# Swapping the halves of a complex state: writes across partitions in place of products with a constant matrix

### Which function is being tuned?

```python
def _ssm_combine(left, right):
    a1r, a1i, b1r, b1i = left
    a2r, a2i, b2r, b2i = right
    ar = a2r * a1r - a2i * a1i
    ai = a2r * a1i + a2i * a1r
    br = a2r * b1r - a2i * b1i + b2r
    bi = a2r * b1i + a2i * b1r + b2i
    return (ar, ai, br, bi)

# in _s5_branch: 32 groups of 16 channels, 64 complex states each
_, _, s_re, s_im = lax.associative_scan(_ssm_combine, (a_re, a_im, bu_re, bu_im), axis=1)
y = (jnp.einsum('blgp,ghp->blgh', s_re, c_re) - jnp.einsum('blgp,ghp->blgh', s_im, c_im))
y = jax.nn.gelu(y.reshape(bsz, seq, D_SSM) + d_skip * uf)
y = y * jax.nn.sigmoid(y @ glu_w + glu_b)
```

### Which lines change?

ScalarE moves each quarter out of its accumulator three times: once straight, and once for each half onto the other 64 partitions of `crossed`. After the scan VectorE writes the product with the sines in two instructions of 64 partitions each, to the other half. The sign that the matrix held is put into the sine table, by a scale for each partition. `turn`, `finish_state` and the semaphores of `j_ps` go; the sum that finishes a state now stands inside `scan_quarter`. ScalarE's move of quarter q from 2 on waits for the finished state of quarter q-2, where it waited for its sine product.

```diff
-    c[:, TURN:TURN + P] = np.concatenate([-eye[:, h:], eye[:, :h]], 1)
+    c[:, SIGNED_TURN] = np.where(np.arange(P) < h, -6.2831845, 6.2831845)
...
-                def turn(n):
-
-                    kind, q = turns[n]
-                    if n >= 2:
-                        pe.wait_ge(j_used, n - 1)
-                    pe.wait_ge(*((drive_moved, q + 1) if kind == "d" else (spread, q + 1)))
-                    x = drive[q % 2] if kind == "d" else sin_part[q % 2]
-                    nc.tensor.matmul(j_ps[:, n % 2, :], self.cst[:, TURN:TURN + P], x.rearrange("p g k -> p (g k)"), start=True,
-                                     stop=True).then_inc(j_done, 1)
...
                 drive_quarter(0)
                 project(10)
                 drive_quarter(1)
-                turn(0)
                 project(11)
                 drive_quarter(2)
                 project(12)
-                turn(1)
-                turn(2)
                 outputs(0)
                 drive_quarter(3)
-                turn(3)
-                turn(4)
                 pe.wait_ge(moved, 12)
                 self.spread_energy(pe, 7, last_top_ps)
                 outputs(1)
-                turn(5)
-                turn(6)
                 outputs(2)
                 scores(0)
                 project(13)
-                turn(7)
                 scores(1)
                 outputs(3)
                 scores(2)
...
                     if q >= 2:
-                        act.wait_ge(spread, q - 1)
-                    nc.scalar.copy(drive[q % 2].rearrange("p g k -> p (g k)"), d_ps[:, q % 2, :]).then_inc(drive_moved, 1)
+                        act.wait_ge(state_ready, q - 1)
+                    half = P // 2
+                    nc.scalar.copy(drive[q % 2].rearrange("p g k -> p (g k)"), d_ps[:, q % 2, :])
+                    nc.scalar.copy(crossed[q % 2][0:half].rearrange("p g k -> p (g k)"), d_ps[half:P, q % 2, :])
+                    nc.scalar.copy(crossed[q % 2][half:P].rearrange("p g k -> p (g k)"), d_ps[0:half, q % 2, :]).then_inc(drive_moved, 1)
...
-                nc.scalar.activation(sin[:, :, :], sin[:, :, :], ACT.Sin, scale=6.2831845).then_inc(trig, 1)
+                nc.scalar.activation(sin[:, :, :], sin[:, :, :], ACT.Sin, scale=self.cst[:, SIGNED_TURN:SIGNED_TURN + 1]).then_inc(trig, 1)
...
-                    v.wait_ge(j_done, n + 1)
-                    nc.vector.tensor_tensor(sin_part[b][:, :, 1:], by_group(j_ps[:, n % 2, :])[:, :, 0:STEPS - 1],
-                                            sin[:, gs, 1:STEPS], MUL).then_inc(j_used, 1)
-                    v.wait_ge(j_used, n + 1)
-                    tt(turned[b][:, :, 1:], turned[b][:, :, 1:], sin_part[b][:, :, 1:], SUB)
+                    nc.vector.tensor_tensor(crossed[b][:, :, 0:STEPS - 1], crossed[b][:, :, 0:STEPS - 1], sin[:, gs, 1:STEPS],
+                                            MUL).then_inc(crossed_ready, 1)
+                    v.wait_ge(crossed_ready, 2 * q + 1)
+                    tt(turned[b][:, :, 1:], turned[b][:, :, 1:], crossed[b][:, :, 0:STEPS - 1], SUB)
                     one = lambda x: x.rearrange("p g k -> p (g k)")
 
                     c.link(nc.vector.tensor_tensor_scan(one(drive[b]), one(rho[:, :, :]), one(turned[b]), 0.0, MUL, ADD))
-                    tt(state[q], drive[b], cos[:, gs, 0:STEPS], MUL)
-                    nc.vector.tensor_tensor(sin_part[b], drive[b], sin[:, gs, 0:STEPS], MUL).then_inc(spread, 1)
+                    half = P // 2
+                    for to, frm in ((slice(0, half), slice(half, P)), (slice(half, P), slice(0, half))):
+                        last = nc.vector.tensor_tensor(crossed[b][to], drive[b][frm], sin[frm, gs, 0:STEPS], MUL)
+                    last.then_inc(crossed_ready, 1)
+                    nc.vector.tensor_tensor(state[q], drive[b], cos[:, gs, 0:STEPS], MUL).then_inc(spread, 1)
                     v.wait_ge(spread, q + 1)
-
-                def finish_state(n):
-                    q = turns[n][1]
-                    v.wait_ge(j_done, n + 1)
-                    nc.vector.tensor_tensor(state[q], state[q], by_group(j_ps[:, n % 2, :]), ADD).then_inc(state_ready, 1)
+                    v.wait_ge(crossed_ready, 2 * q + 2)
+                    nc.vector.tensor_tensor(state[q], state[q], crossed[b], SUB).then_inc(state_ready, 1)
                     v.wait_ge(state_ready, q + 1)
-                    v.sem_inc(j_used, 1)
...
                 scan_quarter(0)
                 v.wait_ge(moved, 11)
                 measure_gate(slice(0, 2))
-                finish_state(1)
+                scan_quarter(1)
+                measure_gate(slice(2, 4))
                 scan_quarter(2)
-                measure_gate(slice(2, 4))
-                finish_state(3)
-                scan_quarter(4)
-                finish_state(5)
                 self.scale_piece(v, 7, last_top_ps)
                 self.piece_lo(v, 7)
-                scan_quarter(6)
+                scan_quarter(3)
                 v.wait_ge(bias_in, 16 * 8)
                 v.wait_ge(mask_loaded, 16)
                 soften(0)
-                finish_state(7)
                 soften(1)
```

More of the change, by code:

```diff
@@ L67 @@
 SLOT_OF = [0, 2, 0, 1, 2, 0, 1, 2]
-IDENT, TOP, BOT, NBOT, TURN, ONES, TAU, MINUS_HALF, KS, MS, CONSTS = (
-    0, 128, 256, 384, 512, 640, 768, 769, 770, 770 + STEPS + 1, 770 + STEPS + 1 + TILES)
+IDENT, TOP, BOT, NBOT, ONES, TAU, MINUS_HALF, SIGNED_TURN, KS, MS, CONSTS = (
+    0, 128, 256, 384, 512, 640, 641, 642, 643, 643 + STEPS + 1, 643 + STEPS + 1 + TILES)
 LRE, LIM, LDT, GAIN, SINK, GLU_B, SMALLS = 0, 32, 64, 96, 104, 112, 116
@@ L967, in own_tokens @@
             turned = [by_group(mixed[:, 2 + n, :]) for n in range(2)]
-            sin_part = [by_group(mixed[:, 4 + n, :]) for n in range(2)]
+            crossed = [by_group(mixed[:, 4 + n, :]) for n in range(2)]
             state = [by_group(mixed[:, 6 + n, :]) for n in range(4)]
@@ L985, in own_tokens @@
                 "in_done", "in_moved")
-            state0_ready, angle, half_sin, squared, trig, driven, drive_moved, j_done, j_used, spread, state_ready = self.sem(
-                ctx, "state0_ready", "angle", "half_sin", "squared", "trig", "driven", "drive_moved", "j_done", "j_used",
+            state0_ready, angle, half_sin, trig, driven, drive_moved, crossed_ready, spread, state_ready = self.sem(
+                ctx, "state0_ready", "angle", "half_sin", "trig", "driven", "drive_moved", "crossed_ready",
                 "spread", "state_ready")
@@ L1054, in own_tokens @@
             last_use = lambda p: max(n for n, u in enumerate(uses) if u[0] == p)
-            turns = [(kind, q) for q in range(4) for kind in "ds"]
             block = ctx.enter_context(nc.Block())
@@ L1251, in turn_weights @@
                     pe.wait_ge(normed, n + 1)
-                    if n == 0:
-                        pe.wait_ge(j_used, len(turns))
-                    else:
+                    if n > 0:
                         pe.wait_ge(p_moved, n)
@@ L1591, in whole_turns, with scan_quarter @@
                     v.wait_ge(whole_ready, n + 1)
-                def scan_quarter(n):
-                    q = turns[n][1]
+                def scan_quarter(q):
                     gs = slice(q * QUARTER, (q + 1) * QUARTER)
```

### Where does the old version spend its time?

The page is one execution under the profiler, slowest core; times in us unless marked ns, Lnnn a source line. Parts: engine busy times, 40 slices in busy tenths (PEclk is TensorE's granted clock), DMA queues, the critical chain, the costliest instruction groups (busy, mean ns, idle before and its releaser), DMA issues. The chain is left out here.

```text
span 552.3 us, 6005 instructions; the slowest of 8 cores (547.5 to 552.3 us)
## 1 busy us (share of the span) xinstructions
PE 435.4 (79%) x2179; PEld 236.5 (43%) x2179; DVE 387.6 (70%) x545; ACT 248.2 (45%) x365; POOL 228.7 (41%) x203
## 2 busy tenths in 40 slices
PE   1186859769859799979986759988989896389995
PEld 1143424323324445544653324746547663244442
DVE  2757678888976737657679385888858784667652
ACT  2656255465553333322222254355443569388321
POOL 0445537464356646674567698003500014300010
PEclk9999898978979889999999689999998899579998
DMA  8902172132121211202012941432403246500041
GB/s 242 325 1 77 58 210 72 62 134 77 76 77 77 76 20 58 77 0 77 19 39 84 153 91 16 101 123 36 127 15 119 39 99 178 200 1 0 1 153 76
DMA packets 22886, 47.87 MB, mean 87 GB/s; under 512 B 14008, under 2 KB 15736, under 8 KB 19128
## 3 DMA queue, kind: packets, MB, share of 16 engines
q1 hardware_dynamic: 22856, 47.49, 29.4%
HBM read 41.42 MB, written 4.61 MB: 83 GB/s over the span
## 5 line engine op out<-in xcount | busy, mean ns | idle before, releaser
L811 PE MATMUL past_acc<-all_weights,past_ring_hi 128*128 128x512 f16 x448 | 143.7, 405 | 0.0
L811 PE MATMUL past_acc<-all_weights,past_ring_lo 128*128 128x512 f16 x224 | 89.9, 401 | 0.0
L1164 PE MATMUL own_acc<-all_weights 128*128 128x512 f16 x312 | 74.0, 397 | 5.6 <-PEq L266 5.6
L811 PEld LDWEIGHTS past_acc<-all_weights,past_ring_hi 128*128 128x128 f16 x448 | 46.7, 106 | 55.8 <-issue 12.5
L711 POOL TENSOR_TENSOR past_sq<-past_sq 128x1024 f32<-128x1024 f32 (+1 forms) x30 | 56.5, 1883 | 29.6 <-ACT past_sq L389 28.4
L403 ACT ACTIVATE past_u<-past_acc,all_top 128x512 f32<-128x512 f32 x28 | 19.0, 680 | 81.2 <-PE past_acc L811 81.2
L246 ACT ACTIVATE all_weights<-all_weights,all_gain_scaled 128x256 f16<-128x256 f32 (+1 forms) x64 | 31.8, 529 | 50.0 <-DVE all_top L234 27.2
L254 DVE SCALAR_TENSOR_TENSOR all_weights<-all_weights,all_gain_scaled 128x256 f16<-128x256 f32 (+1 forms) x64 | 49.1, 813 | 6.8 <-ACT all_weights L246 6.5
L1164 PEld LDWEIGHTS own_acc<-all_weights 128*128 128x128 f16 x312 | 31.4, 103 | 44.4 <-issue 12.7
L718 POOL TENSOR_TENSOR past_rstd<-past_rstd,all_cst 128x2 f32<-128x2 f32 x16 | 21.5, 1342 | 62.0 <-DVE past_rstd L481 62.0
L625 DVE TENSOR_TENSOR past_spun<-past_v_ps,past_e_cs 128x448 f32<-128x448 f32 x42 | 24.0, 618 | 24.5 <-PE past_v_ps L821 24.3
(11 more groups left out here) (277 smaller groups left out, 879.0 us busy)
## 6 DMA issues: line engine op xcount, KB each, us to landing
past_raw_two<-in_x_t SPq DMA_DIRECT2D x11, 1024.0 KB, 5.0
all_weights<-in_w SPq DMA_DIRECT2D x9, 1024.0 KB, 6.1
all_weights<-in_x_t SPq DMA_DIRECT2D x5, 1024.0 KB, 6.6
past_u<-rows SPq DMA_DIRECT2D x4, 768.0 KB, 6.2
all_weights<-in_w_out SPq DMA_DIRECT2D x1, 2560.0 KB, 14.0
own_cos<-in_x_own SPq DMA_DIRECT2D x4, 512.0 KB, 9.9
out<-own_sin SPq DMA_DIRECT2D x8, 256.0 KB, 2.1
all_weights<-in_w_out SPq DMA_DIRECT2D x1, 1536.0 KB, 6.6
```

Of the source, the lines that this page charges most:

```text
L811: last = nc.tensor.matmul(acc[:, t % 2, :], x[:, b % 2, k, at], w[:, k, :], start=m == 0, stop=m == len(steps) - 1)
L1164: last = nc.tensor.matmul(out, w[:, k, c0:c0 + P], x[:, k, :], start=m == 0, stop=m == last_step)
```

### How long did it take before?

| what | value |
|---|---|
| time, median of 2 runs | 567.69 us (556.74 to 578.65) |
| profiled execution, its own time | 554.09 us |
| profiled execution, span of the slowest core | 552.3 us (8 cores: 547.5 to 552.3) |
| busy, share of the span: TensorE | 435.4 us, 79% |
| busy: VectorE | 387.6 us, 70% |
| busy: ScalarE | 248.2 us, 45% |
| busy: GpSimd | 228.7 us, 41% |
| the eight products with the constant matrix (L1217, 16 passes) | 592 to 1061 ns a pass, starts 399.3 to 445.6 us |
| the four quarters on VectorE | 409.3 to 448.7 us |
| TensorE / VectorE / ScalarE busy from 409 to 425 us | 13.67 / 14.06 / 4.02 us |
| the same from 440 to 453 us | 12.17 / 11.92 / 7.77 us |

### What did the forecast say?

From 409 to 453 us VectorE's order of work, with its waits for TensorE, was taken to bound the kernel. Gains and costs summed to 0 us on about 556 us; forecast 556.5 us, range 552 to 568 us.

### Faster or slower?

Run time went up by 0.55%.

| | kernel before | changed kernel |
|---|---|---|
| time, median of all runs | 558.8 us | 561.88 us |
| ratio to before, with its 95% interval | 1 | 1.0055 (1.0035 to 1.0075) |
| profiled execution, span of the slowest core | 552.3 us | 557.0 us |
| mean granted TensorE clock of the cores, profiled execution | 0.913 to 0.934 | 0.896 to 0.904 |

The changed kernel is slower by 0.55%, about 3.1 us (0.0055 x 558.8), and that is clear of the measurement's uncertainty. The medians take in all runs, disturbed ones too; the ratio leaves those out, and so do the spans of the median core further down.

A forecast was written before the change was run, and what follows sets the result against it.

The forecast's parts named there:

- No change: Whole kernel: time within 2% of before, chance 0.90; faster or slower by over 2%, 0.05 each.
- a sum of 0 us: Whole kernel: all gains and costs together come to 0 us, within half a microsecond either way, on about 556 us.
- The step that failed: Quarters, 409 to 453 us: VectorE's order of work counts, not the eight TensorE products, most of whose time is hidden.
- The wait on the order of TensorE's program: Last quarter: state ready near 445.7 instead of 448.7 us, but second scores come first; outputs at 448.6, 3 us gain lost.
- Half instructions on VectorE: Sine product after the scan: two 64-partition instructions for one of 128, each 0.69 us and a gap; 2.9 us more.
- The prediction's way to 562 us: VectorE's sine products: writes to the other 64 partitions at half rate, eight costing 5.6 us more; strongest way to slower.
- ScalarE's extra copies: Ahead of the sines: four copies, about 2.0 us, against 1.95 us idle; cost nothing, or 0.1 us.
- VectorE's delay: First bias addition, after the last quarter's sum: starts 0.9 us later (2.9 - 2.7 + 0.7), near 445.7 us.

### Why was the prediction wrong?

**The main cause.** The change is slower because TensorE's clock stands at half, on its slowest core from about 414 to 448 us, in the stretch where the products with the constant matrix were. With eight such products put back at their old places, their result unread and all the rest of the change kept, the mean clock from 409 to 445 us was 0.95 and not 0.57, and the kernel took 0.9986 of the time of before (0.9947 to 1.0025), against 1.0055 (1.0035 to 1.0075) for the change. With the products merely taken out of the kernel before, and no other work added, the clock was 0.61, and the last quarter's outputs on TensorE began 45.77 us after VectorE's last operation on the cosine table (below: after the tables; medians of the eight cores), against 40.81 us before, 45.30 us in the change and 40.30 us with the products put back. The span of the median core in the timed runs says the same: 552.6 us before, 556.4 us in the change, 552.5 us with the products put back, 556.8 us with them taken out of the kernel before.

**"No change".** A time within 2% was forecast, with a sum of 0 us; measured were 3.1 us more, a small loss but one clear of its interval. The stated range, 552 to 568 us, held the median of 561.88 us. Of the 5.4 us between that and the 556.5 us forecast, 2.3 us are the base: the kernel before had a median of 558.8 us.

**The step that failed.** It was to put the removal of the eight products at nothing for TensorE: "not the eight products as such, most of whose time lies under other work". True as to the time that they took, and wrong as to what they did: in the kernel before, TensorE idled for 2.33 us, the clock fell just behind that (0.52 from 415 to 418 us), and the two products there, 3.56 us, were followed by outputs at the full clock. The sum let the second scores wait for VectorE's bias addition alone. That takes for granted that TensorE would have its outputs, first scores and projection done by then, as at 1.00, in a kernel that runs them at 0.50. With the change, TensorE idles for 5.86 us, goes straight into 128x64 products, and all of it is stretched: a drive 3.62 us for 1.95, a projection 7.38 us for 5.35. By this the second scores, put at 446.9 us, started at 451.29 us: they waited for the projection, which ended last, and not for VectorE, whose bias addition had ended at 447.5 us.

The Trainium skill has the rule on its page "TensorE: Matmul & The Clock Gate", section "What's actually happening": "the default state is throttled, and activity releases the throttle." The fall in the idle stretch of 5.86 us, to 0.50, agrees with it. The return does not, if activity is read as the busy time of a profile, and here the measurement decides: with TensorE busy for 25.96 of 26.00 us the clock stayed at 0.50, and it came back only in the projection with its 128x512 float16 products.

**The wait on the order of TensorE's program: right, where the clock holds.** The prediction said that the last state would be ready 3 us earlier in vain, as the second scores must come first, and put the last outputs at 448.6 us. With the products put back they started at 448.76 us, against 448.71 us in the kernel before (40.30 and 40.70 us after the tables in these cores), right behind the second scores and these right behind the bias addition. There the 3 us went as forecast, and the time was that of before.

**Half instructions on VectorE: right.** One for 64 partitions was put at 0.69 us; two took 1.38 us. Writing to the other half took no longer than that. The prediction's way to 562 us, writes to the other 64 partitions at half the rate, did not occur: the time came out near that figure for another reason.

**ScalarE's extra copies: too small.** The four ahead of the sines were put at 0.5 us each and nearly hidden in an idle time of 1.95 us. They took 0.58 us, 0.6 us with the gap, so 2.4 us in all. VectorE waited 6.46 us for the tables in the changed kernel, with or without the products put back, against 5.80 us before: a loss of 0.66 us and not of 0.1 us, in which the sine with a scale for each partition has 0.09 us (2.01 for 1.92).

**VectorE's delay.** The bias addition was put 0.9 us later. Counted from the tables, it came at 36.75 us in the kernel before (median of the cores), at 37.38 us with the products put back, 0.6 us later, and at 38.55 us in the change. The last 1.2 us are again the clock: the second outputs ended late on TensorE, ScalarE moved them at 434.23 us, and VectorE waited 1.89 us for the weights behind that.

**What stays open.** Two conditions go together here, the longer idle time and the missing products, and the runs do not share the loss out between them. Taking the products out of the kernel before also made the idle time 5.75 us, and putting them back into the changed kernel made it 0.82 us in seven cores, where the clock then did not fall. Filling the idle stretch kept the clock up for the first outputs, and it fell later behind idle times of 1.27 us and less; two products behind an idle time of 5.04 us brought it back on two of eight cores. The loss from the tables to the last quarter's outputs, 4.5 us in the profiled executions (45.30 - 40.81), is more than the 3.1 us of the timed ratio. The median core of the timed runs lost 3.8 us (556.4 - 552.6), and the time goes by the slowest core, which ended 5.6 us behind the median one before (558.2 us) and 3.5 us behind it in the change (560.0 us). Such a late core hides a part of the loss. In the one profiled execution that has one (560.8 us, with the products put back) it was late by 8 us or more ahead of this stage; why, stays open. The profiled execution of the kernel before was a good one besides: its 554.09 us lie below all 31 timed runs (from 555.48 us).

### What carries over to other kernels?

Before taking products off TensorE, look at the granted clock around them in stretches of a few microseconds of the profile, and not only at busy time. If the engine idles ahead of them and small products follow, durations read at the full clock may not hold for the kernel without them, as they did not here; work out the sum at both levels. Here the waits that VectorE was spared were worth nothing, as TensorE's own program, in its fixed order, had become the last to arrive.

### What did the runs show of the hardware?

- TensorE can be busy without its clock coming back: outputs, drive and scores (128x64 and 64x128 float32 products) kept it busy for 25.96 of 26.00 us at 0.50. It returned during the projection of 128x512 float16 products, in all eight cores of the changed kernel.
- The same happened in one core of the kernel before: core 4 had a mean clock of 0.54 from 425 to 440 us, and its last outputs came 43.51 us after the tables, against 40.58 to 40.95 us on the other seven.
- Eight float32 products of 128x512 whose result nobody reads can pay for themselves: put into the changed kernel they made the stage up to the last outputs 5.0 us shorter (40.30 us after the tables for 45.30 us) and the median core's span 3.9 us shorter (552.5 us for 556.4 us).
- TensorE's clock can fall behind short idle times: in the kernel before behind 2.33 and 1.76 us, and with the idle stretch filled behind 1.27 us and less, there with small float32 products between them.
- An instruction on 64 partitions that writes to the other 64 took as long as one on 128 of the same free size (512 float32): 0.69 us on VectorE, 0.58 us on ScalarE.
